# Final gathers from the rows of the rounds alone, the spare loop's rows added by products with a slot-token table

## The chip, the cores and the metric

The kernel runs on one core of a Trainium2 chip, written by hand for its engines: PE (TensorE, matrix products into PSUM), DVE (VectorE), ACT (ScalarE), POOL (GpSimd) and SP (SyncE, which here only issues DMAs). Each engine works through its own list of instructions in order; they meet at semaphores only. The metric is the device time of one execution in microseconds.

## The reference, cut to what matters

One step of a one-layer hybrid decoder: a token mixer (state space branch and windowed attention), then a mixture of experts, then a final norm. 1,024 prompt tokens and 32 sample tokens run together, D = 1024. Every token is sent to 2 of 32 experts, each a gated MLP with 256 hidden channels:

```python
out = jnp.zeros_like(x)
for e in range(N_EXPERTS):
    hid = jax.nn.silu(x @ p['w_exp_gate'][l, e]) * (x @ p['w_exp_up'][l, e])
    out = out + combine[:, e:e + 1] * (hid @ p['w_exp_down'][l, e])
...
x = x + gt2 * hier_moe(h, l, p)
y = rmsnorm(x, p['g_final'])
```

`combine` is zero for all experts but the token's two. `gt2` is one row for the prompt and one row for each sample sequence.

## The kernel before, in words

All of the change but one edit lies in the last block (from L2210). Tokens are in nine tiles: eight of 128 prompt tokens, and tile 8 with the 32 sample tokens. `x2`, the value after the mixer, stays in SBUF; the normed input of the experts goes to DRAM as `h2_rows`.

**Rounds.** Each (token, expert) pair gets a slot. Experts 0 to 29 own 96 slots each, expert 30 owns 64, expert 31 none: 23 rounds (`ROUNDS`) of 128 slots. In round b POOL gathers the 128 rows of the slots' tokens from `h2_rows` (L2278), PE turns them (`turn_x`, L2447), ACT copies them (L2598), PE makes gate and up (`gate_up`, L2468), ACT and DVE make the hidden rows (L2604, L2942), PE turns them (`turn_hid`, L2477) and makes the output rows (`down`, L2490), ACT copies their first half (L2610) and DVE the second (L2955) into `y_e[b % 2]`, and ACT stores them to `expert_rows` in DRAM (L2615). SP loads the weights of the experts ahead.

**The loop over spare blocks.** Pairs that find no slot (all of expert 31's, and what another expert has above its own) go to spare blocks of 128, each of one expert; there is room for 25 (`OVB`), and at least one runs. How many there are, DVE works out on the chip (`overflow_blocks`, `overflow_slots`, `overflow_batch`, `overflow_map`, L2874 to L2935, between the rounds); every engine reads that number into a register (`loop_turns`, L2184) and runs its loop so often. A turn: POOL copies the weights and tokens of the block and gathers its rows (L2294, L2295, L2298), PE turns them (L2527), ACT copies them (L2632), PE makes gate and up (L2532), ACT and DVE the hidden rows (L2634, L2974), PE turns these (L2536), DVE copies them (L2977), PE makes the output rows in PSUM banks 4 and 5 (L2542), ACT and DVE copy them (L2636, L2979), and ACT stores them to `expert_rows` behind the rows of the rounds and waits for the store (L2639, L2640). PE's loop starts when the copies of the last round are done; POOL's starts as soon as the gather buffer is free, in round 22.

**Final gathers and final norm.** When the loop's store and the rounds' stores have landed, ACT raises `s_rows` (L2643). POOL then gathers for each tile the rows of its tokens' first slots (L2308) into `gr[t]`, and three tiles later the rows of their second slots, added in flight (L2314). DVE multiplies them by `gate2` (L2987), adds them to `x2` (L2994), ACT squares, sums and takes the root (L2649, L2651), DVE scales by the inverse root and by `g_final` (L2992, L2997, L3000), and SP stores the tile (L2260).

**Zeros.** `expert_rows` has room for all 48 blocks; in the attention stage POOL fills 24 of the 25 spare ones with zeros (L857 to L863), 12 stores of 1 MB that follow PE's progress, and then stores the new values (L878, L881).

Of the kernel before, what the change touches and what calls it, by code (L numbers as in the profile page):

```python
# [14 lines left out]
ALU = mybir.AluOpType  # L15
# [6 lines left out]
P = 128  # L22
# [36 lines left out]
def rows_of(t):  # L59
    return P if t < TT else NS  # L60
# [15 lines left out]
def build(nc, I, O, scratch):  # L76
    ctx = ExitStack()
    with ctx:
# [764 lines left out]
        with ExitStack() as st:  # L843
# [4 lines left out]
            u_s = sb("u_s", [NS, SSM_W], stack=st)  # L848
            zeros = sb("zero_rows", [P, D], stack=st)
            g_att = sb("gate_units_att", [P, GB, CW], stack=st)  # L850

            with nc.Block() as block:  # L852
                @block.gpsimd
                def _(pool):


                    nc.gpsimd.memset(zeros[:, :], 0.0).then_inc(s_zr, 1)  # L857
                    pool.wait_ge(s_zr, 1)
                    for b in range(ROUNDS + 1, NBLK, 2):

                        pool.wait_ge(s_pv, (b - ROUNDS + 1) * NU // NBLK)
                        pool.dma_start(scratch["expert_rows"][b * P:(b + 2) * P, :].rearrange("(b p) d -> p b d", p=P),
                                       zeros[:, :].unsqueeze(1).to_broadcast([P, 2, D])).then_inc(s_zst, 16)  # L863
# [20 lines left out]
                    pool.wait_ge(s_zst, 16 * (OVB // 2))  # L884

# [1195 lines left out]
        idx = sb("idx", [P, 1], I32)  # L2081
        lw = sb("loop_weight", [P, 1])
        ss_half, s_half5 = sb("ss_of_first_half", [P, 1]), sem("first_half_of_last_tile_in_psum")
# [69 lines left out]
        def use_of(e, slots):  # L2153
# [26 lines left out]
                                               sem("loop_gate_activated"), sem("loop_hidden_ready"))  # L2180
        s_lth, s_lthc, s_ldn, s_ldna, s_ldnd, s_lyst = (sem("loop_hidden_t_in_psum"), sem("loop_hidden_t_copied"), sem("loop_down_in_psum"),
                                                        sem("loop_down_copied_act"), sem("loop_down_copied_dve"), sem("loop_rows_stored"))

# [9 lines left out]
        def load_down(sp, e):  # L2193
# [6 lines left out]
            sem("x3_ready"), sem("x3_squares"), sem("x3_mean_square"), sem("x3_root"), sem("y_ready"), sem("y_stored"))  # L2200
        s_dve8, s_rows = sem("dve_chain8"), sem("all_rows_stored")
        gr = [big[:, 7232 + 1024 * t:8256 + 1024 * t] for t in range(NT)]
        sq8 = ring_all[:, 0:D]
# [6 lines left out]
        with nc.Block() as block:  # L2210
# [52 lines left out]
            def _(pool):  # L2263
# [28 lines left out]
                turns = loop_turns(pool)  # L2292
                with pool.Fori(0, turns) as n:
                    nc.gpsimd.tensor_copy(lw[:, :], w_ov[:, bass.ds(n, 1)]).then_inc(s_lix, 1)  # L2294
                    nc.gpsimd.tensor_copy(idx[:, :], tok_ov[:, bass.ds(n, 1)]).then_inc(s_lix, 1)  # L2295
                    pool.wait_ge(s_lix, 2 * n + 2)
# [21 lines left out]
            def _(pe):  # L2318
# [199 lines left out]
                pe.wait_ge(s_ovr, 1)  # L2518
                pe.wait_ge(s_txc, ROUNDS)
                pe.wait_ge(s_thc, ROUNDS)  # L2520
                pe.wait_ge(s_dna, ROUNDS)
                pe.wait_ge(s_dnd, ROUNDS)
                turns = loop_turns(pe)
                with pe.Fori(0, turns) as n:
# [14 lines left out]
                    pe.wait_ge(s_lwd, 16 * (n + 1))  # L2539
                    for f in range(2):  # L2540
                        for k in range(2):
                            m = T_.matmul(bank[4 + f], turned(lhid_t)[:, k, :], l_dn[:, k, f * 512:(f + 1) * 512], start=(k == 0), stop=(k == 1))  # L2542
                    m.then_inc(s_ldn, 1)
                    pe.wait_ge(s_ldna, n + 1)
                    pe.wait_ge(s_ldnd, n + 1)
                    pe.sem_inc(s_lseen, 1)
            @block.scalar
            def _(act):
# [77 lines left out]
                store(ROUNDS - 1)  # L2626
                act.wait_ge(s_yst[1], 16 * (ROUNDS // 2))
                act.wait_ge(s_hid, ROUNDS)
                turns = loop_turns(act)
                with act.Fori(0, turns) as n:  # L2630
                    act.wait_ge(s_ltx, n + 1)
                    A.activation(lx_t.rearrange("p (a c) -> p a c", a=2), psum[:, 2:4, :], ACT.Copy).then_inc(s_ltxc, 1)  # L2632
                    act.wait_ge(s_lgu, n + 1)
                    A.activation(lsil, bank[7][:, 0:FF], ACT.Silu).then_inc(s_lsil, 1)  # L2634
                    act.wait_ge(s_ldn, n + 1)
                    A.activation(ly[:, 0:512], bank[4], ACT.Copy).then_inc(s_ldna, 1)  # L2636
                    act.wait_ge(s_ldna, n + 1)
                    act.wait_ge(s_ldnd, n + 1)
# [14 lines left out]
            def _(dve):  # L2653
# [242 lines left out]
                def overflow_slots():  # L2896
# [60 lines left out]
                for b in range(ROUNDS):  # L2957
# [14 lines left out]
                with dve.Fori(0, turns) as n:  # L2972
                    dve.wait_ge(s_lsil, n + 1)
                    V.scalar_tensor_tensor(out=lhid, in0=lsil, scalar=lw[:, 0:1], in1=bank[7][:, FF:2 * FF],  # L2974
# [3 lines left out]
                    dve.wait_ge(s_ldn, n + 1)  # L2978
                    V.tensor_copy(ly[:, 512:D], bank[5]).then_inc(s_ldnd, 1)  # L2979
                c = Counted(s_dve8)  # L2980
                for t in range(NT + 1):
# [31 lines left out]
_SCRATCH = [("u_new", (NS, SSM_W)), ("att_rows", (N, GROUPS, HEADS, HD + 2)), ("h2_rows", (N, D)), ("gates", (2 * KT, P, N)),  # L3013
            ("expert_rows", (NBLK * P, D)), ("vector_p", (1, 4 * D)), ("vector_s", (NS, 4 * D))]

# [19 lines left out]
```

## Time and profile before

| | us |
|---|---|
| median of 3 runs | 1479.33 |
| lowest and highest of them | 1470.47, 1479.53 |
| profiled execution, its time | 1473.99 |
| profiled execution, its span (first to last instruction) | 1472.2 |
| PE busy in the span | 1331.5 (90%) |
| DVE busy | 563.7 (38%) |
| ACT busy | 288.5 (20%) |
| POOL busy | 126.7 (9%) |

The profile is of one execution; times in its rows count from the start of the span. A number behind a line (x8) counts instructions. In square brackets at the end of a timeline row stands how long the engine was idle before the instruction and what ended the idle time. The granted clock of PE is a share of 2.4 GHz. The chain that ended last is followed back from the last instruction to what released each step.

### The profile page before, as it was taken

The page shows a single profiled execution, that of the slowest core. Times are in us where ns is not written, and L with a number is a line of the kernel's source. Part 1 is how long each engine was busy: PE and PEld are TensorE (multiplying, and loading weights), DVE is VectorE, ACT ScalarE, POOL GpSimd, SP SyncE. Part 2 cuts the span into 40 slices and gives each one's busy share as a digit, 9 for nine tenths or more (in the row PEclk, how much of TensorE's full clock was granted, in tenths as well). Part 3 has the DMA queues.
Part 4 walks back from the last instruction along what each step waited for, and adds up shares of the span by engine and source line. Part 5 has one row for each costly group of instructions (what it writes and reads, how often), then busy time and mean ns, then how long its engine had stood idle before and what let it go on. Part 6 is the DMA issues. An engine that isn't in the chain of part 4 may idle for free. (4 is left out here: it accounts for less than half of the span.)

```text
span 1472.2 us, 20863 instructions
## 1 busy us (share of the span) xinstructions
PE 1331.5 (90%) x8625; PEld 824.0 (56%) x8625; DVE 563.7 (38%) x1210; ACT 288.5 (20%) x689; POOL 126.7 (9%) x138
## 2 busy tenths in 40 slices
PE   4899999999999899989999999999969999999830
PEld 3344458887777566655667566688853333333210
DVE  6643543224342236920651244343653411111118
ACT  4200000014343211123312212111212111111103
POOL 0000010100020060010000000000011000000033
PEclk9999999999999999989999999999969999999965
DMA  8434244224431452331313074611076999999658
GB/s 349 120 112 149 90 149 136 80 68 164 164 132 35 135 183 75 127 82 38 74 54 126 5 237 137 217 71 43 30 267 259 374 376 414 418 416 416 269 141 241
DMA packets 125729, 256.56 MB, mean 174 GB/s; under 512 B 23192, under 2 KB 89384, under 8 KB 116394
## 3 DMA queue, kind: packets, MB, share of 16 engines
q1 hardware_dynamic: 99682, 192.29, 36.5%
q0 software_dynamic: 11264, 34.23, 7.1%
q10 hardware_dynamic: 14688, 28.71, 5.2%
q8 instruction: 69, 1.13, 0.3%
q14 instruction: 26, 0.21, 0.0%
HBM read 207.77 MB, written 50.17 MB: 175 GB/s over the span
## 5 line engine op out<-in xcount | busy, mean ns | idle before, releaser
L1261 PE MATMUL psum<-h_t,ring 128*128 128x352 f32 x384 | 118.2, 466 | 3.6 <-PEq L852 3.6
L2330 PE MATMUL psum<-ring,big 128*128 128x256 f32 x512 | 115.8, 385 | 2.1 <-PEq L2011 2.1
L2330 PEld LDWEIGHTS psum<-ring,big 128*128 128x128 f32 x512 | 97.1, 192 | 16.0 <-issue 3.1
L2468 PE MATMUL psum<-w_gate_up,u_rows 128*32 128x512 f32 x608 | 100.3, 601 | 2.7 <-DMA w_gate_up<-in_w_exp_up 1.2
L2468 PE MATMUL psum<-ring,u_rows 128*32 128x512 f32 x576 | 100.3, 596 | 0.9 <-ACT u_rows L2598 0.9
L1261 PEld LDWEIGHTS psum<-h_t,ring 128*128 128x128 f32 x384 | 72.9, 192 | 42.8 <-issue 5.2
L515 PE MATMUL psum<-ring,h_t 128*128 128x256 f32 x384 | 91.5, 396 | 0.0
L515 PEld LDWEIGHTS psum<-ring,h_t 128*128 128x128 f32 x384 | 85.3, 285 | 3.5 <-issue 0.5
L2490 PE MATMUL psum<-big 128*32 128x512 f32 x736 | 83.7, 595 | 0.8 <-DVE big L2949 0.8
L2942 DVE SCALAR_TENSOR_TENSOR big<-big,weight_of_slot,psum 128x256 f32<-128x256 f32 x23 | 11.0, 480 | 148.0 <-ACT big L2604 148.0
L2039 PE MATMUL psum<-big,h_t 128*128 128x352 f32 x192 | 63.2, 474 | 3.0 <-PEq L1988 3.0
L464 PE MATMUL psum<-big,u_rows 128*128 128x512 f32 x144 | 63.9, 593 | 0.0
L928 PE MATMUL psum<-ring,h_t 128*128 128x512 f32 x128 | 61.2, 621 | 0.0
L2468 PE MATMUL psum<-big,u_rows 128*32 128x512 f32 x288 | 56.5, 594 | 1.6 <-DMA w_gate_up<-in_w_exp_up 1.6
L1029 ACT ACTIVATE p_sb<-s_sb,o_sb 128x128 f32<-128x128 f32 (+1 forms) x96 | 42.0, 439 | 61.0 <-DVE o_sb L997 61.0
L2468 PEld LDWEIGHTS psum<-w_gate_up,u_rows 128*32 128x32 f32 x608 | 26.9, 111 | 46.9 <-issue 45.4
L2039 PEld LDWEIGHTS psum<-big,h_t 128*128 128x128 f32 x192 | 37.5, 196 | 24.5 <-issue 5.0
L761 DVE TENSOR_TENSOR big<-big,psum 128x512 f32<-128x512 f32 x30 | 20.6, 687 | 77.7 <-PE psum L464 77.3
L928 PEld LDWEIGHTS psum<-ring,h_t 128*128 128x128 f32 x128 | 38.9, 316 | 17.2 <-issue 6.0
L2468 PEld LDWEIGHTS psum<-ring,u_rows 128*32 128x32 f32 x576 | 25.9, 110 | 40.0 <-issue 38.9
L464 PE MATMUL psum<-h_t,ring 128*128 128x512 f32 x96 | 45.6, 619 | 2.3 <-DVE h_t L726 2.3
L2490 PEld LDWEIGHTS psum<-big 128*32 128x32 f32 x736 | 21.7, 109 | 45.4 <-issue 41.9
(501 smaller groups left out, 1984.5 us busy)
## 6 DMA issues: line engine op xcount, KB each, us to landing
big<-in_w_exp_down SPq DMA_DIRECT2D x32, 1024.0 KB, 8.4
ring<-in_w_ada SPq DMA_DIRECT2D x24, 1024.0 KB, 7.8
w_gate_up<-in_w_exp_gate SPq DMA_DIRECT2D x13, 1024.0 KB
w_gate_up<-in_w_exp_up SPq DMA_DIRECT2D x13, 1024.0 KB
ring<-in_w_exp_gate SPq DMA_DIRECT2D x13, 1024.0 KB, 6.9
ring<-in_w_exp_up SPq DMA_DIRECT2D x13, 1024.0 KB, 8.9
tmp_expert_rows<-zero_rows POOLq DMA_DIRECT2D x12, 1024.0 KB
ring<-in_w_in SPq DMA_DIRECT2D x11, 1024.0 KB, 10.1
```

What stands on the lines that cost most here:

```text
L464: m = nc.tensor.matmul(bank_of(g, x), a[:, k, :], h[:, k, :], start=(first and k == 0), stop=(last and k == 3), skip_group_check=True)
L515: m = nc.tensor.matmul(bank[e % NB][:, 0:WB], token_cols(b, t, ht3[:, k, :]), w[:, k, :], start=(k == 0), stop=(k == KT - 1))
L761: V.tensor_tensor(out, other, where, ALU.add).then_inc(s_pd, 1)
L928: m = nc.tensor.matmul(bank[7].rearrange("p (b c) -> p b c", b=2), ht3[:, k, t:SEQ:L], w_[:, k], start=(k == 0), stop=(k == KT - 1))
L1029: m = A.activation(p_sb[:, i % 2, s, 0:w], s_sb[:, i % 2, s, 0:w], ACT.Exp, bias=o_sb[:, i % OB, h, HD:HD + 1], scale=1.0, accum_out=o_sb[ ...
L1261: m = T_.matmul(bank[4 + u % 4][:, 0:CW], w_[:, k, c0:c0 + P], ht3[:, k, j * CW:(j + 1) * CW], start=(k == 0), stop=(k == KT - 1))
L2039: T_.matmul(bank[b0 + 2][:, 0:CW], w_bs[:, k, m_ * P:(m_ + 1) * P], y2_t[:, k, tok], start=(k == 0), stop=(k == 3))
L2330: m = T_.matmul(bank[2 * (i % 2) + b // 2][0:r, (b % 2) * WB:(b % 2 + 1) * WB], merged_t[:, k, t * P:t * P + r], w[:, k, :], start=(k == 0 ...
L2468: m = T_.matmul(bank[i][at, :], x_t[i][:, k * P + CHUNK * c:k * P + CHUNK * (c + 1)], w_gu[use_of(e, GSLOTS)[0]][:, :, k, :], start=(k == ...
L2490: m = T_.matmul(bank[4 + f][at, :], turned(hid_t[b % 2])[:, k, at], w_dn[use_of(e, DSLOTS)[0]][:, k, f * 512:(f + 1) * 512], start=(k == 0 ...
L2942: V.scalar_tensor_tensor(out=hid[b % 2], in0=sil[b % 2], scalar=w_slot[:, b:b + 1], in1=bank[b % 2][:, FF:2 * FF], op0=ALU.mult, op1=ALU.m ...
```

## The change

1. The final gathers read rows of the rounds only. A pair that went to a spare block has its slot number cut to `ROUNDS * P`, a row of zeros behind the rounds (two more steps of DVE in `overflow_slots`). `expert_rows` ends there: the 12 stores of zeros become one of a single row. `gr` moves to buffers that the loop leaves free.
2. POOL waits for the rounds' stores and no longer for the loop's, so its final gathers follow behind its own loop. ACT's store of the loop's rows, the wait for it and `s_rows` go.
3. In the loop DVE makes a table `loop_at` (slot by token: 1 where the slot's token is that token of that tile) and a table of gates (`gate2` for a slot with a prompt token, 1 for one with a sample token). The output rows are multiplied by the gates out of PSUM. PE then multiplies the table with them, tile by tile, into four pairs of PSUM banks; for tiles 1, 3, 5 and 7 it first brings x2 itself in by a product with the identity, and ACT copies the sum back to x2. For tiles 0, 2, 4, 6 DVE adds PSUM to x2; for tile 8 it multiplies by the samples' `gate2` first.
4. POOL's wait for `s_lhid` moves from the end of its turn to the front, ahead of its copies and its gather. DVE raises it once ahead of its loop by clearing `spare`, after a small table, a wait for the stores of the odd rounds, and its `loop_turns`.
5. PE reads the number of turns in front of the last `down`; its waits for the copies of the last round move in front of the loop's output products.

```diff
-                    for b in range(ROUNDS + 1, NBLK, 2):
-                        pool.wait_ge(s_pv, (b - ROUNDS + 1) * NU // NBLK)
-                        pool.dma_start(scratch["expert_rows"][b * P:(b + 2) * P, :]..., zeros...).then_inc(s_zst, 16)
+                    pool.dma_start(scratch["expert_rows"][ROUNDS * P:ROUNDS * P + 1, :].rearrange("o (p c) -> p (o c)", p=P),
+                                   zeros[:, :]).then_inc(s_zst, 16)
...
                 with pool.Fori(0, turns) as n:
+                    pool.wait_ge(s_lhid, n + 1)
                     nc.gpsimd.tensor_copy(lw[:, :], w_ov[:, bass.ds(n, 1)]).then_inc(s_lix, 1)
+                    nc.gpsimd.tensor_copy(loop_tok[:, :], tok_ov[:, bass.ds(n, 1)]).then_inc(s_lix, 1)
                     nc.gpsimd.tensor_copy(idx[:, :], tok_ov[:, bass.ds(n, 1)]).then_inc(s_lix, 1)
...
                     pool.wait_ge(s_lxg, 16 * (n + 1))
-                    pool.wait_ge(s_lhid, n + 1)
                     pool.sem_inc(s_lseen, 1)
-                pool.wait_ge(s_rows, 1)
+                pool.wait_ge(s_yst[0], 16 * ((ROUNDS + 1) // 2))
+                pool.wait_ge(s_yst[1], 16 * (ROUNDS // 2))
...
+                turns = loop_turns(pe)
+                pe.wait_ge(s_ovr, 1)
                 down(ROUNDS - 1)
...
-                    pe.wait_ge(s_lhid, n + 1)
+                    pe.wait_ge(s_lhid, n + 2)
...
                     m.then_inc(s_ldn, 1)
-                    pe.wait_ge(s_ldna, n + 1)
-                    pe.wait_ge(s_ldnd, n + 1)
+                    pe.wait_ge(s_ly, n + 1)
+                    for t in range(NT):
+                        if t >= 4 and t - 4 in ADD_ACT:
+                            pe.wait_ge(s_laa, AA * n + ADD_ACT.index(t - 4) + 1)
+                        elif t >= 4:
+                            pe.wait_ge(s_lad, AD * n + ADD_DVE.index(t - 4) + 1)
+                        r = rows_of(t)
+                        for f in range(2):
+                            at = slice(512 * f, 512 * (f + 1))
+                            if t in ADD_ACT:
+                                T_.matmul(PAIR[t % 4][:, f, :], ident[:, :], x2[:, t, at], start=True, stop=False)
+                            m = T_.matmul(PAIR[t % 4][0:r, f, :], loop_at[:, t, 0:r], ly[:, at], start=t not in ADD_ACT, stop=True)
+                        m.then_inc(s_lrp, 1)
+                    pe.wait_ge(s_laa, AA * n + AA)
+                    pe.wait_ge(s_lad, AD * n + AD)
...
-                act.wait_ge(s_yst[1], 16 * (ROUNDS // 2))
...
-                    A.activation(ly[:, 0:512], bank[4], ACT.Copy).then_inc(s_ldna, 1)
-                    act.dma_start(scratch["expert_rows"][bass.ds(P * (n + ROUNDS), P), :], ly).then_inc(s_lyst, 16)
-                    act.wait_ge(s_lyst, 16 * (n + 1))
+                    for a, t in enumerate(ADD_ACT):
+                        act.wait_ge(s_lrp, NT * n + t + 1)
+                        A.activation(x2[:, t, :].rearrange("p (f c) -> p f c", f=2), PAIR[t % 4], ACT.Copy).then_inc(s_laa, 1)
...
-                act.wait_ge(s_yst[0], 16 * ((ROUNDS + 1) // 2))
-                act.sem_inc(s_rows, 1)
...
+                    c.step(dve, V.tensor_scalar(slot_f[:, :, :], slot_f[:, :, :], float(ROUNDS * P), None, ALU.min))
+                    c.step(dve, V.tensor_copy(slot_i[:, :, :], slot_f[:, :, :]))
...
                 copy_down(ROUNDS - 1)
+                c = Counted(s_dve8)
+                c.step(dve, V.tensor_scalar(tile_first, seq[:, 0:NT], -float(P), None, ALU.mult))
+                dve.wait_ge(s_yst[1], 16 * (ROUNDS // 2))
                 turns = loop_turns(dve)
+                V.memset(spare[:, :], 1.0).then_inc(s_lhid, 1)
                 with dve.Fori(0, turns) as n:
+                    dve.wait_ge(s_lix, 3 * n + 3)
+                    V.tensor_scalar(loop_rel, tile_first, loop_tok[:, 0:1], None, ALU.add).then_inc(s_lprep, 1)
...
+                    V.tensor_tensor(loop_at, seq..., loop_rel..., ALU.is_equal).then_inc(s_lprep, 1)
+                    V.tensor_scalar(loop_gate, row_p["gate2"], loop_is[:, 0:1], loop_is[:, 1:2], ALU.mult, ALU.add).then_inc(s_lprep, 1)
...
-                    V.tensor_copy(ly[:, 512:D], bank[5]).then_inc(s_ldnd, 1)
+                    V.tensor_tensor(ly..., PAIR[3], loop_gate..., ALU.mult).then_inc(s_ly, 1)
+                    for a, t in enumerate(ADD_DVE):
+                        r = rows_of(t)
+                        x3 = x2_of(t)[0:r, :].rearrange("p (f c) -> p f c", f=2)
+                        rows = PAIR[t % 4][0:r]
+                        dve.wait_ge(s_lrp, NT * n + t + 1)
+                        if t == TT:
+                            gated = ly[0:r, :].rearrange("p (f c) -> p f c", f=2)
+                            V.tensor_tensor(gated, rows, row_s["gate2"][0:r, :]..., ALU.mult).then_inc(s_lgs, 1)
+                            dve.wait_ge(s_lgs, n + 1)
+                            rows = gated
+                        V.tensor_tensor(x3, x3, rows, ALU.add).then_inc(s_lad, 1)
```

## Rows read from the trace of the kernel before

**Rows 1.** The chain that ended last, 1300 to 1475: start us, us, what.

```profile
1391.75 0.70 DVE u_rows L2955
1392.45 1.32 issue
1393.77 1.17 PE psum L2527 x8
...
1408.09 3.71 PE psum L2542 x8
1411.83 0.70 DVE big L2979
1412.76 5.10 DMA tmp_expert_rows<-big
1418.14 0.26 issue
...
1441.32 11.22 DMA big<-tmp_expert_rows,slot_i
```

**Rows 2.** Timeline of DVE, 1431 to 1472: start us, us, engine, line.

```profile
1431.29 1.22 DVE L2987 TENSOR_TENSOR big<-big,u_rows 128x1024 f32<-128x1024 f32 x1 [18.77 <-DMA big<-tmp_expert_rows,slot_i]
...
1435.18 1.23 DVE L2987 TENSOR_TENSOR big<-big,u_rows 128x1024 f32<-128x1024 f32 x1 [1.41 <-DMA big<-tmp_expert_rows,slot_i]
...
1448.12 1.23 DVE L2987 TENSOR_TENSOR big<-big,u_rows 128x1024 f32<-128x1024 f32 x1 [1.30 <-DMA big<-tmp_expert_rows,slot_i]
...
1452.57 1.22 DVE L2987 TENSOR_TENSOR big<-big,u_rows 128x1024 f32<-128x1024 f32 x1 [0.51 <-DMA big<-tmp_expert_rows,slot_i]
...
1468.53 1.27 DVE L3000 SCALAR_TENSOR_TENSOR big<-big,ss,u_rows 32x1024 f32<-32x1024 f32 x1
```

**Rows 3.** Timeline of POOL and of ACT's store queue, 1355 to 1395.

```profile
1360.28 0.18 POOL L2294 COPY loop_weight<-weight_of_overflow 128x1 f32 x1 [11.70 <-issue]
...
1361.45 1.01 POOL L2298 DMA_INDIRECT big<-tmp_h_rows,idx  x1 [0.88 <-POOL idx L2295]
...
1387.74 0.34 ACTq L2615 DMA_DIRECT2D tmp_expert_rows<-big  x1
```

**Rows 4.** Stretches: us, busy of PE, PEld, DVE, ACT, POOL, clock, DMA, GB/s.

```profile
1392.00:1393.00 1.00, 0.00 (x0) 0.00 (x0) 0.44 (x1) 0.34 (x1) 0.00 (x0) 1.00 0.00 0
...
1406.00:1407.00 1.00, 0.14 (x1) 0.00 (x0) 0.40 (x1) 0.38 (x1) 0.00 (x0) 1.00 0.00 0
...
1396.10:1402.00 5.90, 5.87 (x7) 2.52 (x8) 0.00 (x0) 0.00 (x0) 0.00 (x0) 0.50 0.01 3
1402.00:1406.00 4.00, 4.00 (x10) 1.52 (x8) 0.00 (x0) 0.00 (x0) 0.00 (x0) 1.00 0.00 0
```

**Rows 5.** The chain that ended last, 1100 to 1200, its start.

```profile
1098.16 4.32 DMA big<-tmp_h_rows,token_of_slot
...
1102.53 1.99 PE psum L2447 x8
```

**Rows 6.** The instructions of L2298, the turn's gather.

```profile
DMA to landing us min/median/max: 9.4/9.4/9.4
```

**Rows 7.** Instructions of L2308: duration ns min/median/max, first and last start.

```profile
L2308 POOL DMA_INDIRECT big<-tmp_expert_rows,slot_i x9: 948/968/1770, 1418.4 to 1439.4; - x9
```

**Rows 8.** Instructions of L2700 (ns), and ACT's groups by form (L2598).

```profile
L2700 DVE TENSOR_TENSOR big<-psum,u_rows x7: 1223/1224/1226, 949.3 to 1054.5; 128x1024 f32<-128x1024 f32 x7
...
L2598 ACT ACTIVATE u_rows<-psum 128x1024 f32<-128x1024 f32 x23 | 23.5, 1024 | 29.3 <-PE psum L2447 29.3
```

**Rows 9.** Timeline of PE's weight loads at L2542.

```profile
1408.62 0.19 PEld L2542 LDWEIGHTS psum<-big 128*128 128x128 f32 x1 [0.24 <-issue]
...
1410.77 0.19 PEld L2542 LDWEIGHTS psum<-big 128*128 128x128 f32 x1 [0.24 <-issue]
```

**Rows 10.** A stretch of the attention stage; columns as in rows 4.

```profile
350.00:370.00 20.00, 20.00 (x103) 15.70 (x102) 10.11 (x10) 7.97 (x28) 1.41 (x2) 1.00 0.45 176
```

**Rows 11.** Timeline of DVE behind round 1's slot code.

```profile
1136.13 0.48 DVE L2942 SCALAR_TENSOR_TENSOR big<-big,weight_of_slot,psum 128x256 f32<-128x256 f32 x1 [3.52 <-ACT big L2604]
```

More of the change, by code:

```diff
@@ L848, in build @@
             u_s = sb("u_s", [NS, SSM_W], stack=st)
-            zeros = sb("zero_rows", [P, D], stack=st)
+            zeros = sb("zero_row", [P, KT], stack=st)
             g_att = sb("gate_units_att", [P, GB, CW], stack=st)
@@ L883, in _ @@
                     pool.wait_ge(s_vst, 16 * total)
-                    pool.wait_ge(s_zst, 16 * (OVB // 2))
+                    pool.wait_ge(s_zst, 16)
                 @block.tensor
@@ L2081, in build @@
         idx = sb("idx", [P, 1], I32)
-        lw = sb("loop_weight", [P, 1])
+        lw, loop_tok = sb("loop_weight", [P, 1]), sb("loop_token", [P, 1])
         ss_half, s_half5 = sb("ss_of_first_half", [P, 1]), sem("first_half_of_last_tile_in_psum")
@@ L2180, in build @@
                                                sem("loop_gate_activated"), sem("loop_hidden_ready"))
-        s_lth, s_lthc, s_ldn, s_ldna, s_ldnd, s_lyst = (sem("loop_hidden_t_in_psum"), sem("loop_hidden_t_copied"), sem("loop_down_in_psum"),
-                                                        sem("loop_down_copied_act"), sem("loop_down_copied_dve"), sem("loop_rows_stored"))
+        s_lth, s_lthc, s_ldn, s_ly = (sem("loop_hidden_t_in_psum"), sem("loop_hidden_t_copied"), sem("loop_down_in_psum"),
+                                      sem("loop_rows_gated"))
+        s_lprep, s_lgs = sem("loop_tables_ready"), sem("loop_sample_rows_gated")
+        s_lrp, s_lad, s_laa = sem("loop_rows_of_tile_in_psum"), sem("loop_rows_added_dve"), sem("loop_rows_added_act")
         def loop_turns(eng):
@@ L2200, in build @@
             sem("x3_ready"), sem("x3_squares"), sem("x3_mean_square"), sem("x3_root"), sem("y_ready"), sem("y_stored"))
-        s_dve8, s_rows = sem("dve_chain8"), sem("all_rows_stored")
-        gr = [big[:, 7232 + 1024 * t:8256 + 1024 * t] for t in range(NT)]
+        s_dve8 = sem("dve_chain8")
+        gr = ([ring_all[:, 4096 + 1024 * t:5120 + 1024 * t] for t in range(4)] + [big[:, 12864 + 1024 * t:13888 + 1024 * t] for t in range(4)]
+              + [big[:, 0:1024]])
+        loop_gate, loop_at = w_gu_sb[0][:, 0:D], w_gu_sb[0][:, D:D + NT * P].rearrange("p (t n) -> p t n", t=NT)
+        tile_first, loop_rel, loop_is = (w_gu_sb[0][:, 2304 + 16 * i:2304 + 16 * i + NT] for i in range(3))
+        PAIR = [psum[:, i:i + 2, :] for i in (0, 2, 6, 4)]
+        ADD_ACT = (1, 3, 5, 7)
+        ADD_DVE = (0, 2, 4, 6, TT)
+        AA, AD = len(ADD_ACT), len(ADD_DVE)
         sq8 = ring_all[:, 0:D]
@@ L2516, in _ @@
                         overflow_found(b - 3)
+                turns = loop_turns(pe)
+                pe.wait_ge(s_ovr, 1)
                 down(ROUNDS - 1)
-                pe.wait_ge(s_ovr, 1)
                 pe.wait_ge(s_txc, ROUNDS)
                 pe.wait_ge(s_thc, ROUNDS)
-                pe.wait_ge(s_dna, ROUNDS)
-                pe.wait_ge(s_dnd, ROUNDS)
-                turns = loop_turns(pe)
                 with pe.Fori(0, turns) as n:
@@ L2539, in _ @@
                     pe.wait_ge(s_lwd, 16 * (n + 1))
+                    pe.wait_ge(s_dna, ROUNDS)
+                    pe.wait_ge(s_dnd, ROUNDS)
                     for f in range(2):
@@ L2970, in _ @@
                 copy_down(ROUNDS - 1)
+                c = Counted(s_dve8)
+                c.step(dve, V.tensor_scalar(tile_first, seq[:, 0:NT], -float(P), None, ALU.mult))
+                dve.wait_ge(s_yst[1], 16 * (ROUNDS // 2))
                 turns = loop_turns(dve)
+                V.memset(spare[:, :], 1.0).then_inc(s_lhid, 1)
                 with dve.Fori(0, turns) as n:
+                    dve.wait_ge(s_lix, 3 * n + 3)
+                    V.tensor_scalar(loop_rel, tile_first, loop_tok[:, 0:1], None, ALU.add).then_inc(s_lprep, 1)
+                    V.tensor_scalar(loop_is[:, 0:1], loop_tok[:, 0:1], float(SEQ), None, ALU.is_lt).then_inc(s_lprep, 1)
+                    V.tensor_scalar(loop_is[:, 1:2], loop_tok[:, 0:1], float(SEQ), None, ALU.is_ge).then_inc(s_lprep, 1)
+                    dve.wait_ge(s_lprep, 5 * n + 3)
+                    V.tensor_tensor(loop_at, seq.unsqueeze(1).to_broadcast([P, NT, P]), loop_rel.unsqueeze(2).to_broadcast([P, NT, P]),
+                                    ALU.is_equal).then_inc(s_lprep, 1)
+                    V.tensor_scalar(loop_gate, row_p["gate2"], loop_is[:, 0:1], loop_is[:, 1:2], ALU.mult, ALU.add).then_inc(s_lprep, 1)
+                    dve.wait_ge(s_lprep, 5 * n + 5)
                     dve.wait_ge(s_lsil, n + 1)
@@ L2978, in _ @@
                     dve.wait_ge(s_ldn, n + 1)
-                    V.tensor_copy(ly[:, 512:D], bank[5]).then_inc(s_ldnd, 1)
-                c = Counted(s_dve8)
+                    V.tensor_tensor(ly.rearrange("p (f c) -> p f c", f=2), PAIR[3], loop_gate.rearrange("p (f c) -> p f c", f=2),
+                                    ALU.mult).then_inc(s_ly, 1)
+                    for a, t in enumerate(ADD_DVE):
[5 more added lines that the diff above has]
+                            gated = ly[0:r, :].rearrange("p (f c) -> p f c", f=2)
+                            V.tensor_tensor(gated, rows, row_s["gate2"][0:r, :].rearrange("p (f c) -> p f c", f=2), ALU.mult).then_inc(s_lgs, 1)
+                            dve.wait_ge(s_lgs, n + 1)
+                            rows = gated
+                        V.tensor_tensor(x3, x3, rows, ALU.add).then_inc(s_lad, 1)
+                    dve.wait_ge(s_lad, AD * n + AD)
+                    dve.wait_ge(s_laa, AA * n + AA)
+                    dve.sem_inc(s_lseen, 1)
                 for t in range(NT + 1):
@@ L3013 @@
 _SCRATCH = [("u_new", (NS, SSM_W)), ("att_rows", (N, GROUPS, HEADS, HD + 2)), ("h2_rows", (N, D)), ("gates", (2 * KT, P, N)),
-            ("expert_rows", (NBLK * P, D)), ("vector_p", (1, 4 * D)), ("vector_s", (NS, 4 * D))]
+            ("expert_rows", (ROUNDS * P + 1, D)), ("vector_p", (1, 4 * D)), ("vector_s", (NS, 4 * D))]
 def kernel(**inputs):
```

8 lines of the change are left out of this document (2 added, 6 removed).

## The prediction

> **What bounds the kernel now.** I read the chain that ended last first, then the timeline of the same stretch, then the stretches with the granted clock. Up to 1391.8 us the expert rounds run on PE without a hole worth naming; everything the change touches that can move the end lies behind that. The chain [rows 1] shows it in order: the copy of the last round's rows on VectorE (L2955), 1.32 us in which PE reads the number of turns, then one turn of the loop over spare blocks (L2527 to L2542; each loop line has the instructions of one turn only), the copy of its rows (L2979), the store of these rows with 5.10 us to landing, and only then, at 1418.40, the first final gather. The 18 gathers end with a landing at 1441.32 + 11.22 = 1452.54, 34.1 us after the first issue. VectorE starts on the first gathered tile at 1431.29 and is the bound from there [rows 2]: it lost 1.41 + 1.30 + 0.51 = 3.2 us to gathers still on their way, and needed 38.5 us to the end of its last L3000 at 1469.80. The last output lands 2.4 us later, at the end of the span, 1472.2.
>
> So the stretch from 1411.83 to 1431.29 (19.5 us) has nothing but a store and gathers in it, and 3.2 us more are lost behind it: 22.7 us are what moving the gathers beside the loop can give. The question is what the new way of adding the loop's rows costs on the same path.
>
> **The change, part by part.**
>
> *The turn starts later.* Before, POOL gathered the turn's rows of h2 at 1361.45 [rows 3], 32 us before PE wanted them. Now POOL's loop begins with a wait for a semaphore that VectorE raises once it has copied the last rows of the rounds, made one small table, waited for the stores of the odd rounds, read the number of turns and cleared two columns. Behind that waiting instruction on POOL stand the turn's three copies, its gather, and all 18 final gathers; PE waits for the gather. VectorE's copy ends at 1392.45 [rows 1]. The last odd store was issued 4.7 us before that [rows 3], and the DMA engines carry nothing from 1392 to 1393 [rows 4], so I take its wait as over. A step, a register read and a clearing: PE's own register read and loop entry took 1.32 [rows 1]; I take 1.6 (bounds 1.3 and 3.0): 1394.05. POOL needs 1.17 from its first copy to the issue of the gather [rows 3]; with a third copy (0.18, as the first) and the wake-up I take 1.55: issue at 1395.6. The landing: the first gather of the rounds, on an empty queue, took 4.32 [rows 5]; the loop's own took 9.4 when weights filled the queues [rows 6]. By 1392 the queues are empty here too [rows 4], so 4.3 is the nearer row: PE starts the turn at about 1400.0 instead of 1393.77, **+6.2** (bounds +5.5 and +13).
>
> The issue may be dearer: in the final gathers the same instruction took 0.95 while VectorE was idle and up to 1.77 later [rows 7]. The Trainium skill, page "GPSIMD Engine Reference" (Key points), says that GpSimd shares its SBUF interfaces with VectorE and contends with VectorE instructions that have two SBUF inputs. VectorE builds the slot-token table, an operation of that kind, just when the turn's gather is issued; by that rule and the row the turn starts up to 0.8 us later. For the landing the Trainium skill, page "DMA: Bandwidth & Descriptors" (Anatomy of one DMA), gives about 2.0 us plus bytes at 436 GB/s; by that an estimate for 512 KB is 3.2 us, 1.1 less than the row, and the sum would be 1.1 lower. The row decides.
>
> *The turn itself.* From L2527 to the end of L2542 it took 18.06 us (1393.77 to 1411.83) [rows 1]. In it the clock was at its lower level (0.50, 1.2 GHz) up to 1402 and full after that [rows 4]. Now PE is idle for 8 us before the turn, so it starts at the lower level: eight turned blocks then take 1.99 instead of 1.17 [rows 1, 5]. Against that, in the only other such start (1102.5) the clock rose sooner after the first work, which would leave fewer slow products. I take 18.06 again (bounds -1.5 and +3): products in PSUM at 1418.05. VectorE's table and gates for the turn (1,152 and 1,024 columns, where 1,024 take 1.22 [rows 8]) lie beside the gather and the first products, which leave over 15 us.
>
> *The rows are gated.* A 128x1024 operation of VectorE out of PSUM takes 1.22 [rows 8] in place of the 0.70 copy, and PE waits for it: 1419.4 with two wake-ups.
>
> *Products with the table.* For each of nine tiles two products of 512 columns, and for four tiles two more with the identity to bring x2 into PSUM: 18 + 8 = 26. L2542 shows that one such fp32 product is two instructions (four products, x8 in [rows 1]), and their weight loads at 1408.62 and 1410.77, five apart, show 0.43 each [rows 9]. So 26 x 2 x 0.43 = 22.4 us at full clock, and 0.2 until the last one is in PSUM: 1442.0. VectorE adds (1.22 [rows 8]) and ScalarE copies (1.02 [rows 8]) one tile each while PE spends 1.7 + 3.4 on a pair, with four PSUM pairs to run ahead in, so both are hidden by PE until the last tile. That is the sample tile: VectorE gates it and adds it, two operations of 1.2 by the same row: 1444.4. Leaving the loop costs ScalarE and POOL 0.26 together before [rows 1]; I take 0.3: 1444.7.
>
> *The final gathers.* They are issued once the turn's rows have landed, from about 1400.5, 34.1 us of them: done at 1434.6, 10 us before VectorE wants the first. All of their time is hidden; if they came 10 us later they would begin to show.
>
> *The final norm.* VectorE's 38.5 less the 3.2 of stalls is 35.3; ScalarE's table load at its first root, covered by a stall before, may show with 0.3. 1444.7 + 35.6 = 1480.3, and 2.4 for the last store: 1482.7.
>
> *Edits at nothing.* The 12 stores of zeros ran while PE was busy 20.00 of every 20 us [rows 10], so that taking them out gives nothing, and the value stores that move up behind them on POOL's queue stand in the same cover (bounds -1 and +1 for DMA traffic). Two more small steps in the slot code stand before a VectorE idle time of 3.52 us [rows 11]. PE's register read in front of the last product falls into its wait for VectorE there.
>
> **Sum** against the profiled execution: -22.7 (waits gone), +6.2 (turn later), +1.4 (gating), +22.6 (products), +2.4 (sample tile), +0.6 (loop exit, table load): +10.5. Its span 1472.2 becomes 1482.7, its time 1473.99 becomes 1484.5. The median of the runs shown, 1479.33, lies 5.3 above the profiled execution; on it the sum gives 1489.8, **1490 us**, 0.7% slower. A measurement of this kernel can tell about 1% (14.8 us) from no change.
>
> **Rivals.**
>
> *A: the products run at the lower clock.* The clock fell to 0.50 before 1396 though PE had turned blocks a moment earlier [rows 1, 4]; here PE waits 1.35 us for the gating after the product and twice more for the hidden rows. If it falls there, 22.4 becomes up to 44.7: +32.8, 1512. Against it: the clock stayed full over a like hole behind 1406 in the old turn [rows 4].
>
> *B: a product with the table is one instruction, not two,* as the turned blocks are (x8 for eight in L2527, [rows 1]). Then the 26 products take 11.2, the sum is -0.7, and the kernel is not slower: 1479. It decides from some 12 us of products downward. Against it: all four products of L2542 emitted two [rows 1, 9], and these have its shape.
>
> *C: the turn's gather or the hand-over to POOL is slow,* as the 9.4 of [rows 6], or the 3.0 for VectorE's step: +5 to +6.5, 1495 to 1497. For it: the 9.4 is this very line's. Against: at 1396 nothing else is on the queues.
>
> *D: the gathers do not run beside the loop* (held by a store's landing or POOL's loop exit). Then the 12.9 us from first gather to first pair and the 3.2 of stalls come back: 1506.
>
> **How the numbers follow.** Forecast 0.70, A 0.08, B 0.05, C 0.12, D 0.03, 0.02 for a gain that I don't see. Range 1476 to 1506: from B with a low run, through the forecast with its bounds (+6 to +15), to C and D; A is left out. Slower by over 1% needs 14.8: a tenth of the forecast's own chance, most of C, all of A and D: 0.24. Faster by over 1%: 0.02. Within 1%: 0.74.
>
> **What would show it.** Right: the turn's first L2527-like row near 1400, 8 us of idle PE before it; 52 product instructions at 0.43 over 22 us; final gathers from about 1400 to 1435 with no VectorE wait on them; VectorE's final stage starting near 1445 and taking 35 to 36. Wrong: a turn that starts before 1397 or after 1405, products that take 12 or 40 us, or VectorE waiting for a gathered tile.

## The result and the profile after

| | before | after |
|---|---|---|
| median, us | 1479.09 (4 runs, 1470.47 to 1479.53) | 1490.0 (4 runs, 1485.78 to 1493.74) |
| profiled execution: time, span | 1473.99, 1472.2 | 1485.78, 1484.0 |
| copy of the last round's rows starts | 1391.75 | 1393.16 |
| from there to the end of the span ("the tail") | 80.5 | 90.8 |

After takes 1.0089 of before [1.006, 1.0118]: 0.9% slower, where 0.7% was forecast. The tail, which is the stretch that the prediction summed, grew by 10.4 us; 10.5 was the sum.

The chain that ended last in the kernel after, 1300 to 1487 (start us, us, what), answers [rows 1]. The edits have moved the lines: L2533 is the turned blocks (L2527 before), L2550 the output products (L2542), L3010 the gating, L2562 and L2563 the products with identity and table, L3019 and L3022 the additions to x2, L3032 to L3045 the final norm (L2987 to L3000). The first row is the part of the copy that lies on the chain, 0.19 of 0.69.

```profile
1393.16 0.19 DVE u_rows L2973
1393.35 0.42 issue
1393.77 0.17 DVE w_gate_up L2990
...
1396.48 5.06 DMA big<-tmp_h_rows,idx
1401.58 1.99 PE psum L2533 x8
...
1404.75 8.89 PE psum L2538 x16
...
1415.57 3.71 PE psum L2550 x8
1419.31 1.24 DVE big L3010
1420.59 1.98 PE psum L2563 x4
1422.58 0.86 PE psum L2562 x2
...
1440.60 2.71 PE psum L2563 x6
1443.33 1.22 DVE big L3019
1444.58 1.22 DVE big L3022
...
1446.21 1.24 DVE ring L3032
```

No store and no final gather is in it any more. In their place stand the new hand-over (VectorE's table and count, POOL's copies, the turn's gather) and the products: from 1420.59 to 1443.31 it is PE alone, one row behind the other. A row with x2 and 0.86 is one 128x512 product: two instructions of 0.43.

Timelines of VectorE and POOL in the kernel after (the number in brackets at the end is the idle time before the row and what ended it), for [rows 2, 3, 7]:

```profile
1394.92 0.06 DVE L2993 MEMSET spare<- 128x2 f32 x1 [1.00 <-DVE w_gate_up L2990]
1395.17 0.18 POOL L2301 COPY loop_weight<-weight_of_overflow 128x1 f32 x1 [45.16 <-DVE spare L2993]
1396.03 1.36 DVE L3000 TENSOR_TENSOR w_gate_up<-band_mask,w_gate_up 128x1152 f32<-128x1152 f32 x1
1396.48 1.79 POOL L2306 DMA_INDIRECT big<-tmp_h_rows,idx  x1 [0.87 <-POOL idx L2303]
1402.89 0.96 POOL L2316 DMA_INDIRECT ring<-tmp_expert_rows,slot_i  x1 [4.62 <-issue]
1433.71 1.35 POOL L2322 DMA_INDIRECT big<-tmp_expert_rows,slot_i  x1 [1.52 <-DMA big<-tmp_expert_rows,slot_i]
1446.21 1.23 DVE L3032 TENSOR_TENSOR ring<-ring,u_rows 128x1024 f32<-128x1024 f32 x1 [0.42 <-DVE big L3022]
1480.33 1.27 DVE L3045 SCALAR_TENSOR_TENSOR big<-big,ss,u_rows 32x1024 f32<-32x1024 f32 x1
```

POOL sat 45.16 us in front of the turn's copies, until VectorE cleared `spare`. The final gathers are issued from 1402.89 to 1433.71, beside the loop. VectorE's first operation on a gathered tile (the multiplication by `gate2`, 1446.21) waits for VectorE's own last instruction (0.42); before, it waited 18.77 for a gather and lost 3.2 more on later ones [rows 2].

How long a second gather takes from issue to landing (L2322, which adds in flight; us):

```profile
DMA to landing us min/median/max: 7.6/10.0/12.4
```

The last one, issued at 1433.71, took the shortest time, 7.6: it has landed at 1441.3, and VectorE reaches its tile only at the end.

Stretches of the kernel after, columns as in [rows 4]:

```profile
1402.00:1403.00 1.00, 1.00 (x7) 1.00 (x6) 0.00 (x0) 0.00 (x0) 0.10 (x1) 0.50 0.02 8
1407.00:1408.00 1.00, 1.00 (x2) 0.34 (x1) 0.00 (x0) 0.00 (x0) 0.69 (x2) 0.50 0.88 299
1409.00:1410.00 1.00, 1.00 (x3) 0.38 (x2) 0.00 (x0) 0.00 (x0) 0.69 (x2) 1.00 0.85 320
1424.00:1443.00 19.00, 19.00 (x45) 7.77 (x43) 3.66 (x3) 4.09 (x4) 5.48 (x4) 1.00 0.87 202
```

PE had been idle since the last round's products (8.48 us by its timeline); the turn starts at the lower level (0.50, 1.2 GHz), the clock is back at 1.00 (2.4 GHz) before 1409, and stays there over the products, although the gathers keep the DMA engines at 0.87 meanwhile.

### The profile page after: what moved, and what is told of

It is laid out like the page before. It is cut to its first block and busy times, and to the rows that moved or that the text cites. A ratio compares the mean times of both kernels' runs of the same rounds, so it can differ in the third digit from the quotient of the medians.

```text
span 1484.0 us, 20992 instructions
## 1 busy us (share of the span) xinstructions
PE 1354.6 (91%) x8677; PEld 833.2 (56%) x8677; DVE 574.4 (39%) x1225; ACT 292.0 (20%) x692; POOL 114.7 (8%) x128
## 3 DMA queue, kind: packets, MB, share of 16 engines
q8 instruction: 69, 1.13, 0.3%
## 5 line engine op out<-in xcount | busy, mean ns | idle before, releaser
L2338 PE MATMUL psum<-ring,big 128*128 128x256 f32 x512 | 115.8, 385 | 2.1 <-PEq L2008 2.1
L2338 PEld LDWEIGHTS psum<-ring,big 128*128 128x128 f32 x512 | 97.1, 192 | 16.0 <-issue 3.1
L515 PE MATMUL psum<-ring,h_t 128*128 128x256 f32 x384 | 91.5, 395 | 0.0
L515 PEld LDWEIGHTS psum<-ring,h_t 128*128 128x128 f32 x384 | 85.3, 285 | 3.5 <-issue 0.5
## 6 DMA issues: line engine op xcount, KB each, us to landing
ring<-in_w_exp_gate SPq DMA_DIRECT2D x13, 1024.0 KB, 10.5
```

The lines of the kernel that those rows point to most:

```text
L515: m = nc.tensor.matmul(bank[e % NB][:, 0:WB], token_cols(b, t, ht3[:, k, :]), w[:, k, :], start=(k == 0), stop=(k == KT - 1))
L2338: m = T_.matmul(bank[2 * (i % 2) + b // 2][0:r, (b % 2) * WB:(b % 2 + 1) * WB], merged_t[:, k, t * P:t * P + r], w[:, k, :], start=(k == 0 ...
```

## The experiments

Eight kernels were run, each built from the changed one (e0 is that kernel unaltered). Times differ between runs mostly ahead of the tail (e0 shows that), so each is read by two numbers: its ratio to the kernel before, and the length of its tail in the profiled execution.

| | ratio to before | tail, us | copy to turn, us | turned blocks to last output product, us |
|---|---|---|---|---|
| before | 1 | 80.5 | 2.0 | 18.0 |
| after | 1.0089 [1.006, 1.0118] | 90.8 | 8.4 | 17.7 |
| e0, unaltered | 1.0071 [1.0045, 1.0097] | 90.5 | 8.3 | 17.5 |
| e1, turn's gather early | 0.9993 [0.9971, 1.0015] | 82.6 | -0.1 | 18.1 |
| e2, no products | 0.9895 [0.9835, 0.9956] | 66.6 | 8.4 | 17.6 |
| e3, VectorE adds all tiles | 1.0026 [0.9998, 1.0055] | 84.7 | 8.4 | 18.6 |
| e4, table after the gather | one time only | 91.3 | 7.7 | 18.8 |
| e5, e1 and e3 | 0.9964 [0.9941, 0.9986] | 75.6 | -0.1 | 18.0 |
| e6, zeros back | 1.0093 [1.0062, 1.0123] | 91.8 | 8.4 | 18.7 |
| e8, e5 with the sample tile first | 0.9961 [0.9938, 0.9984] | 74.6 | -0.1 | 18.3 |

"Copy to turn" runs from the start of the copy of the last round's rows to PE's first turned block of the loop; the last column runs from that block to the end of the output products.

**e0: the changed kernel once more.** No edit; it gives the spread that the others are read against.

> The changed kernel once more, beside the kernel before. From the copy of the last round's rows to the end of the span the two traces have 80.5 us before and 90.8 after; what lies ahead of it has ended anywhere from 1389.7 to 1400.5 in the traces so far, and nothing of the change is held to be late there. Theory: 90 to 91.5 us behind the copy, ratio 1.006 to 1.009. Rival (the change also slows what lies ahead): a ratio of 1.009 or more, and the part ahead longer than in the kernel before by 2 us and more.

The instructions of `turn_x` (line, engine, operation, count, duration ns min/median/max, first and last start), first in the kernel after, then in e0:

```profile
L2455 PE MATMUL psum<-ident,big x184: 274/276/478, 1102.3 to 1373.6; 128*128 128x128 f32 x184
```

```profile
L2455 PE MATMUL psum<-ident,big x184: 273/277/478, 1111.3 to 1382.6; 128*128 128x128 f32 x184
```

The same code comes to its rounds 9.0 us later in this execution; from the first to the last of these instructions it is 271.3 in both, and the tails are 90.8 and 90.5. So a span is no measure of an edit at the end, and the tail is. The 1.4 us by which the kernel after was behind at 1393.16 lie within this spread. The lag builds up over the program: 2.4 us at 212 (the first start of L515 on PE), 5.9 at 933 (L2338), 9.0 at the rounds. What causes it stays open. In this execution the copy starts 10.4 us later than before the change (1402.19), one of the two signs that were named for the rival; but e3 and e4, whose code is the same up to there, start it at 1391.87 and 1389.62, around the 1391.75 of the kernel before, and the ratio of 1.0071 is near what the tail alone makes (10.0 of 1477 us, 1.0068). So nothing shows the change to be late ahead of the tail.

**e1: the turn's gather goes early again.** VectorE raises the semaphore in round 6, behind the map of the spare blocks, instead of behind its copies of the last round:

```diff
                         overflow_map()
+                        V.memset(spare[:, :], 1.0).then_inc(s_lhid, 1)
...
                 turns = loop_turns(dve)
-                V.memset(spare[:, :], 1.0).then_inc(s_lhid, 1)
```

> The clearing that raises the semaphore moves from behind the last round to behind round 6, so that POOL gathers the turn's rows in round 22, as before the change. Theory (late turn and products on one path): PE starts the turn right behind its last product of the rounds, some 8.4 us earlier than in the changed kernel, final gathers start up to 4 us earlier, and the time falls by 7 to 9 us, to a ratio of about 1.003 against the kernel before. Rival (the final gathers bound the end): it falls by no more than the 3 to 4 us by which the gathers come earlier, ratio 1.006 to 1.007.

Timeline of POOL in e1:

```profile
1364.25 1.01 POOL L2306 DMA_INDIRECT big<-tmp_h_rows,idx  x1 [0.87 <-POOL idx L2303]
1398.72 1.12 POOL L2316 DMA_INDIRECT ring<-tmp_expert_rows,slot_i  x1 [33.45 <-DMA tmp_expert_rows<-u_rows]
```

And the chain that ended last:

```profile
1394.61 0.70 DVE u_rows L2973
...
1397.13 1.03 ACT u_rows L2652
1398.29 8.60 PE psum L2538 x16
```

PE's timeline has the turned blocks:

```profile
1394.49 1.16 PE L2533 MATMUL psum<-ident,big 128*128 128x128 f32 x8
```

The gather stands 30 us ahead of its use, as in [rows 3], and PE turns the blocks at 1394.49 at full clock. The tail is 8.2 shorter, as expected. By the ratios, 0.9993 over e0's 1.0071 is 0.8% or 11 us less, with intervals that hold 8.2. The forecast ratio of 1.003 lies outside the interval: it started from the 1.0089 of the kernel after; from the tail alone (82.6 against 80.5) comes 1.0014, which the interval holds. By the ratio this kernel can't be told from the one before; by the tail, 2.1 of the 10.4 us are left. The final gathers now start behind the last store of the rounds, 4.1 us after that copy (1398.72 less 1394.61) and no longer 9.7, and still nothing waits for them: it is the hand-over ahead of the turn that cost this, not the gathers. The turn now starts 0.1 ahead of the copy, where before the change it started 2.0 behind: that is edit 5, PE's early read of the number of turns, which the late gather hides in the kernel after. Only 0.7 of it comes through, since ScalarE's copy of the turned blocks starts 2.5 behind the start of that copy in place of 3.2.

**e2: no products.** PE's products with the table and the identity, ScalarE's copies back and all additions to x2 go; the rows of the loop are then missing from the sum.

```diff
-                    for t in range(NT):
-                        ...
-                                T_.matmul(PAIR[t % 4][:, f, :], ident[:, :], x2[:, t, at], start=True, stop=False)
-                            m = T_.matmul(PAIR[t % 4][0:r, f, :], loop_at[:, t, 0:r], ly[:, at], start=t not in ADD_ACT, stop=True)
...
-                        V.tensor_tensor(x3, x3, rows, ALU.add).then_inc(s_lad, 1)
```

> The products with the table and the adds to x2 are left out, so that the loop's rows are missing from the output; the rest of the turn, the table and the gating stay. Theory: the 22.7 us of products and the 2.5 us of the sample tile go, VectorE's final stage starts some 25 us earlier, near 1421, and loses 0 to 4 us to gathers on their way: 21 to 25 us less than the changed kernel, ratio 0.992 to 0.995. Rival (the final gathers bound the end): the final stage waits for gathers most of what is freed, and the gain is 10 us or less, ratio 1.002 or more.

Timeline of VectorE in e2:

```profile
1427.60 1.22 DVE L3001 TENSOR_TENSOR ring<-ring,u_rows 128x1024 f32<-128x1024 f32 x1
...
1434.77 1.28 DVE L3014 SCALAR_TENSOR_TENSOR ring<-h_t,ss,u_rows 128x1024 f32<-128x1024 f32 x1 [1.80 <-DMA u_rows<-in_g_final]
```

The tail is 24.2 shorter. From the first product to the last addition stood 1420.59 to 1445.80 in the kernel after, 25.2, and with the loop exit 25.6: all of it is on the path. (The forecast ratio, 0.992 to 0.995, was high against the 0.9895 measured, whose interval holds it; the tail is within the 21 to 25 expected.) No row of VectorE's final stage waits for a gather. 1.8 come back as a new wait: `g_final` is loaded by SP behind the output products (issue at 1426.71), takes 7.97 to land beside the gathers by the chain, and VectorE is now there before it. 25.6 less 1.8 is 23.8; the other 0.4 are smaller differences, most of them ahead of the products. Such a cover (the products hid this load) shows only when it is taken away.

**e3: VectorE adds all tiles.** The eight products with the identity go, and ScalarE's four copies back; VectorE adds nine tiles instead of five.

```diff
-        ADD_ACT = (1, 3, 5, 7)
-        ADD_DVE = (0, 2, 4, 6, TT)
+        ADD_ACT = ()
+        ADD_DVE = tuple(range(NT))
```

> The identity products for tiles 1, 3, 5 and 7 go; VectorE adds all nine tiles to x2, ScalarE none. Theory (PE's instruction count sets the products' time): 16 of 52 instructions at 0.43 fewer, 6.9 us less, products over 15.5 us, VectorE's adds of 1.22 hidden behind PE's 1.72 for a tile; ratio about 1.004. Rival (taking the tiles out of PSUM sets it): nine adds on VectorE in a row instead of five, no gain or up to 3 us more, ratio 1.009 to 1.011.

The chain that ended last in e3:

```profile
1400.23 1.98 PE psum L2533 x8
...
1403.40 9.78 PE psum L2538 x16
...
1420.12 15.85 PE psum L2563 x36
```

The products take 15.85 in place of 22.7: 16 instructions fewer at 0.43 are 6.9, as expected. The tail is only 6.1 shorter, since the same gate and up products took 9.78 here and 8.89 in the kernel after. VectorE keeps up: 1.22 for an addition against 1.7 for a tile's two products. By the ratios, 1.0026 over 1.0071, it is 0.4% or 6.6 us. The identity products moved work from an engine with slack to the one that bounds.

**e4: the table after the gather.** VectorE waits for the turn's rows, not only for POOL's copies, before it builds the table.

```diff
-                    dve.wait_ge(s_lix, 3 * n + 3)
+                    dve.wait_ge(s_lxg, 16 * (n + 1))
```

> VectorE builds the turn's table and gates only when the turn's gather has landed. Theory (VectorE's two-input work slows POOL's issue of the gather): the issue takes 1.0 us instead of 1.79 and the landing 4.3 instead of 5.06 from its start, and the turn starts 0.8 us earlier after the clearing. Rival (the issue is slow because it is the first behind a loop's register addressing or because the store of the last round shares the queues): 1.79 and 5.06 stay.

Timeline of POOL in e4, and behind it the chain:

```profile
1392.95 1.01 POOL L2306 DMA_INDIRECT big<-tmp_h_rows,idx  x1 [0.87 <-POOL idx L2303]
```

```profile
1392.95 4.35 DMA big<-tmp_h_rows,idx
1397.35 1.99 PE psum L2533 x8
...
1400.52 9.92 PE psum L2538 x16
```

The issue took 1.01 in place of 1.79 and the landing came 4.35 after its start in place of 5.06: VectorE's table beside it had cost 0.7 (in the five executions that make the table beside the gather, the landing came 4.92 to 5.06 after the start). That step did what was expected of it, but the tail grew by 0.5: in the turn after it the clock rose later. Two stretches of e4, columns as in [rows 4]:

```profile
1405.00:1406.00 1.00, 1.00 (x3) 0.48 (x2) 0.00 (x0) 0.00 (x0) 0.69 (x2) 0.50 0.95 307
1406.00:1407.00 1.00, 1.00 (x4) 0.49 (x3) 0.00 (x0) 0.00 (x0) 0.88 (x1) 0.93 0.87 295
```

The lower level lasted from the turn's start at 1397.35 to 1406, about 8.7 us, against less than 7.5 in the kernel after (1401.58 to before 1409). With one execution of each it stays open whether the earlier start caused this or chance did; e3 and e6, whose hand-over was not touched, have turns as long (18.6 and 18.7).

**e5: e1 and e3 together.** Both edits as above.

> Both edits: POOL gathers the turn's rows in round 22, and VectorE adds all nine tiles, with 18 products. Theory (the two terms add up, since they lie one behind the other on one path): 90.8 - 8.3 - 6.9 = 75.6 us from the copy of the last round's rows to the end, 4.9 less than before the change, ratio 0.996 to 0.998. Rival (with both gone VectorE reaches the final stage before the gathers have come): stalls of 2 to 4 us on gathered tiles, 78 to 80 us, ratio 0.999.

The chain that ended last in e5:

```profile
1394.86 0.70 DVE u_rows L2971
...
1396.34 0.59 ACTq L2185
...
1397.37 1.03 ACT u_rows L2651
...
1414.07 15.85 PE psum L2563 x36
...
1432.72 1.24 DVE ring L3029
```

The tail is 75.6, 4.9 below that of the kernel before, and the ratio is 0.9964 [0.9941, 0.9986] (median 1471.95 of 12 runs): this version beats both kernels. The last final gather is issued 2.4 ahead of VectorE's first operation on a gathered tile and lands 7.7 later, at 1438.0, when VectorE is at the first tiles. Its own tile comes last, and no row of VectorE's final stage waits for a gather. From the timelines of POOL and of VectorE in e5:

```profile
1430.29 1.35 POOL L2322 DMA_INDIRECT big<-tmp_expert_rows,slot_i  x1 [1.40 <-DMA big<-tmp_expert_rows,slot_i]
1432.72 1.23 DVE L3029 TENSOR_TENSOR ring<-ring,u_rows 128x1024 f32<-128x1024 f32 x1 [0.33 <-DVE big L3020]
```

What is late next is ScalarE's copy at 1397.37: PE has turned the blocks by 1395.9 (1394.73 + 1.16), but ScalarE issues the last store of the rounds first and then reads the number of turns (0.59 in ACTq L2185). PE read its own earlier.

**e6: the zeros back.** The 13 MB of zeros are written again, into an `expert_rows` of its old size; all the rest stays as after.

```diff
-                    pool.dma_start(scratch["expert_rows"][ROUNDS * P:ROUNDS * P + 1, :]..., zeros...).then_inc(s_zst, 16)
+                    pool.dma_start(scratch["expert_rows"][ROUNDS * P:(ROUNDS + 1) * P, :], zeros[:, :]).then_inc(s_zst, 16)
+                    for b in range(ROUNDS + 1, NBLK, 2):
+                        pool.wait_ge(s_pv, (b - ROUNDS + 1) * NU // NBLK)
+                        pool.dma_start(scratch["expert_rows"][b * P:(b + 2) * P, :]..., zeros...).then_inc(s_zst, 16)
```

> The changed kernel with the 12 stores of zeros of 1 MB put back in the attention stage, and one of 512 KB for the first spare block. Theory (PE covers them): no difference to the changed kernel beyond 1 us; the start of the first round's turned blocks within the 1100 to 1110 of the other runs. Rival (their traffic costs something there, so that their going was a hidden gain): 2 to 5 us more ahead of the rounds.

The stretch in which they run, 350 to 700, in the kernel after and in e6 (columns as in [rows 4]):

```profile
350.00:700.00 350.00, 333.27 (x2253) 231.63 (x2252) 138.42 (x281) 90.39 (x289) 33.84 (x11) 0.98 0.25 77
```

```profile
350.00:700.00 350.00, 333.58 (x2252) 231.90 (x2253) 138.91 (x281) 90.57 (x289) 48.70 (x36) 0.98 0.35 112
```

Without the zeros POOL is busy 15 us less and the DMA engines carry 77 GB/s in place of 112; PE does the same work in the same time. The first blocks of the rounds are turned at 1102.7 in e6 and at 1102.3 in the kernel after, and the ratio, 1.0093, does not differ from 1.0089 and 1.0071 beyond their intervals; the tail is 1.0 longer, as its turn is (18.7 and 17.7). PE starts a later stage (L2338, L2342 in e6) at 933.0 in the kernel after and at 932.0 in e6. So the rival's 2 to 5 us do not show in PE's work; this rests on one execution of each, since the ratios, with 0.3% to either side, could not tell so little.

**e8: the sample tile first.** As e5, but the tile that needs two operations of VectorE is the first of the nine and not the last. PE's products follow the same order, and the gated sample rows get a buffer of their own, since the products still read `ly`.

```diff
-        ADD_DVE = tuple(range(NT))
+        ADD_DVE = (TT,) + tuple(range(TT))
...
+        gated_s = w_gu_sb[0][0:NS, 2560:2560 + D]
...
+                    for a, t in enumerate(ADD_DVE):
```

> As the kernel with both edits, and the sample tile goes first in the products, so that its gating and adding lie beside PE's work for the next tiles. Theory: only one add of 1.2 us is left behind the last product instead of 2.5: 74.4 us behind the copy, ratio 0.995 to 0.997. Rival (the first tile's two operations delay VectorE's adds until PE waits for PSUM): no gain over the kernel with both edits.

The tail is 74.6, 1.0 less than e5's and near the 74.4 expected: by the chain 1.2 us less lie between the last product and the final stage, and the gate and up products took 0.25 more. The ratio, 0.9961, can't be told from e5's 0.9964.

## Why the prediction was right

Its terms, as they came out in the profiled execution:

| term | predicted | measured |
|---|---|---|
| waits gone (store and gathers 19.5, stalls 3.2) | -22.7 | -22.6 |
| turn starts later | +6.2 | +6.4 |
| turn itself | 0 | -0.3 |
| gating | +1.4 | +1.3 |
| products | +22.6 | +22.7 |
| sample tile | +2.4 | +2.5 |
| loop exit, table load | +0.6 | +0.4 |
| **sum** | **+10.5** | **+10.4** |

- *Waits gone.* The 19.5 are gone with the store (no row of it in the chain after), and VectorE's final stage took 35.4 (1446.21 to 1481.60) in place of 38.5: 3.1 of the 3.2. (The 19.5 hold the copy L2979 of 0.70, which the gating replaces and which the gating's term counts in full.) The gathers started at 1402.89, not 1400.5; POOL was later than assumed by 1.35 between the landing of the turn's rows (1401.54) and the first of them. Their length was misread. The landing at 1452.54, from which the prediction took 34.1 us for all 18, is that of the gather issued at 1441.32; three more were issued behind it (the row of L2314 below). The last, issued at 1449.1, landed 11.0 later: 41.7 us for all 18. In the kernel after it was 38.4 (1402.89 to 1441.3), so they ended 6.7 later than forecast and 4.9 ahead of VectorE's first use, not 10. The slack was halved, but all of it stayed hidden. e1 and e5, where they start at 1398.7 and 1399.0 beside a faster loop, show no wait for them either. ScalarE's table load, for which 0.3 was put in, shows with 0.1 in the 35.4.
- *Turn later.* Two errors cancelled. VectorE's step took 1.13 (copy's end at 1393.85 to 1394.98) and not 1.6. The gather took 5.06 to its landing and not 4.3, since its issue ran 1.79 beside VectorE's table; e4 takes the table away and finds 1.01 and 4.35. The cost of this was given in the prediction as up to 0.8. This agrees with the Trainium skill, page "GPSIMD Engine Reference" (Key points), by which GpSimd contends with two-input instructions of VectorE for shared SBUF interfaces. The estimate of 3.2 us for the landing, by the Trainium skill, page "DMA: Bandwidth & Descriptors" (Anatomy of one DMA), was low: the quiet one of e4 measured 4.35 from the start of the issue, near the 4.32 of [rows 5].
- *Turn itself.* It started at the lower clock, as said: the turned blocks took 1.99 in place of 1.17, and with the earlier rise the gate and up products took 8.89 in place of 10.03. Other executions with the same late start took 17.5 to 18.8 for the turn, so the -0.3 is no more than their spread.
- *Products.* 52 instructions of 0.43 at full clock (PE has 8677 in place of 8625). PE's busy time proves nothing here: it rose by 23.1 to 1354.6, but e0, the same code, has 1362.0. e2 finds them, with the two additions behind, on the path in full; e3 finds 0.43 for each instruction left out.
- *Edits at nothing.* The zeros: e6. PE's read in front of the last output products left its idle time there at 0.82 (0.77 before). The two steps in the slot code were not run by themselves; e3 and e4 leave no room for more than the spread ahead of the tail.

The instructions of L2314, the second gathers, in the kernel before (duration ns min/median/max, first and last start):

```profile
L2314 POOL DMA_INDIRECT big<-tmp_expert_rows,slot_i x9: 1432/1585/2401, 1423.4 to 1449.1; - x9
```

The rivals: A (products at the lower clock) falls by the row with 1.00 over all of them, B by 52 instructions rather than 26, D by the issues from 1402.89 on. Of C 0.76 came, from VectorE's table beside the gather's issue; neither a landing of 9.4 nor a step of 3.0. One sum of the chances doesn't come out: with "most of C", the parts of "slower by over 1%" add up to more than the 0.24 that it gives, which holds only half of C.

That the sums agree to 0.1 is luck: tails of the same code at the end are 90.8, 90.5 (e0) and 91.8 (e6), so the tail grew by 10.0 to 11.3 over the one trace of the kernel before. The median of 1490.0 against a forecast of 1490 is also closer than the measurement supports: the medians of the unaltered kernel after were 1490.0 and 1489.03, those of the kernel before 1476.58 to 1479.09 from one comparison to the next. What holds is the ratio and the tail.

The sum also says why a change that removes 22.6 us of waiting loses: it puts PE, which had been idle there, on the path with 22.7 us of fp32 products, and pays 6.4 us more for a hand-over that e1 does without (in the one turn that these inputs give; more turns were not run). Eight of the 26 products could be additions on VectorE, which idles between its own (e3). Without these two the same idea is 0.4% faster than before.

## What to carry to other kernels

When a wait at the end of a kernel is replaced by work, price the work by the engine that will do it, and look for the engine that idles meanwhile: here 6.9 us of products only spared VectorE additions that fit beside the others. A semaphore that is moved to guard one buffer also holds whatever stands behind the waiting instruction; follow the first DMA behind it to its reader, and raise the semaphore where the buffer is really free. To judge an edit at the end of a kernel whose runs spread by several us, measure from a fixed point just ahead of it.

## What the runs showed of the hardware beyond the expectation

- One indirect gather's issue on POOL took 1.79 us beside VectorE's 128x1152 comparison of two inputs (L3000), and 1.01 without it (e4); its rows landed 5.06 after the start in place of 4.35.
- The same turn, from its first turned block to the last output product, took 17.5 to 18.8 us in the ten profiled executions. In e4 a step that was 0.7 us faster was followed by a longer stretch at the lower clock, and the tail gained nothing. Gains below a microsecond ahead of a clock rise can't be read from one execution.
- Executions of the same code differ by 9 us ahead of the rounds (e0), with rounds and tail equal to 0.3 us.
